# Layer 1's modulation: from dot products on VectorE to matrix products on TensorE

### What is the reference?

```python
def _modulation(cond, w_mod, b_mod):
    m = jax.nn.silu(cond) @ w_mod + b_mod
    return jnp.split(m[:, None, :], 6, axis=-1)
...
for l in range(DEPTH):
    sh1, sc1, g1, sh2, sc2, g2 = _modulation(cond, w_mod[l], b_mod[l])
    h = _rmsnorm(x, norm1[l]) * (1 + sc1) + sh1
    mix, s_f, s_b = _token_mixer(h, ...)      # gated linear attention and a Fourier branch
    x = x + g1 * mix
    h = _rmsnorm(x, norm2[l]) * (1 + sc2) + sh2
    x = x + g2 * _peer(h, ...)                # 128 of 16384 experts for each token, gathered
```

### What does the change do?

All 24 blocks of layer 1 are made on TensorE, with the weights as the stationary operand and the two conditioning vectors as two moving columns: 16 matmuls a block. Six blocks stand behind the first six state steps of each of the four heads of the latents in layer 0. Their weights, 24 MB in 1 MB blocks, come through the ring of slots. VectorE adds the bias in one instruction. The late conditioning and all of layer 1's dot products are gone. At the start ScalarE makes the sigmoid of the broadcast conditioning with Exp, Ln and Exp, where VectorE had an addition and a reciprocal.

```diff
@@ -103,6 +104,8 @@
                 gla += [("v", l, s, h), ("r", l, s, h), ("u", l, s, h)]
+                if (l, s) == (0, LAT):
+                    gla += [("mod_next", h * MOD_PER_HEAD + j) for j in range(MOD_PER_HEAD)]
                 if h < HEADS - 1:
@@ -113,8 +116,8 @@
 FILLS = fill_order()
-MOD_ROWS = [(l, j) for l in range(DEPTH) for j in range(MODS) if l > 0 or j >= MOD_FIRST]
-MOD_EARLY, MOD_UNDER_CTX, MOD_BEFORE_QUERIES = MODS // 3 - MOD_FIRST, 28, 36
+MOD_ROWS = range(MOD_FIRST, MODS)
+MOD_EARLY = MODS // 3 - MOD_FIRST
 FILL = {what: n for n, what in enumerate(FILLS)}
...
@@ -313,8 +313,10 @@
     out["vectors"] = np.concatenate([a.reshape(-1, P).T for a in head + layers], 1)
-    out["w_mod_first"] = chunks(f["w_mod"], WCOLS)[0, :MOD_FIRST]
-    out["w_mod_turned"] = f["w_mod"].transpose(0, 2, 1).reshape(DEPTH, MODS, 2, P, D).transpose(0, 1, 3, 2, 4)
+    w_mod = chunks(f["w_mod"], WCOLS)
+    out["w_mod_first"] = w_mod[0, :MOD_FIRST]
+    out["w_mod_next"] = w_mod[1]
+    out["w_mod_turned"] = f["w_mod"][0].T.reshape(MODS, 2, P, D).transpose(0, 2, 1, 3)
     out["cond_rows"] = np.broadcast_to(np.stack([f["c_ctx"].reshape(D), f["c"].reshape(D)]), (P, 2, D))
...
@@ -546,7 +543,7 @@
         s_crow, s_csig, s_mdot = sem("cond_rows_loaded"), sem("cond_rows_exp"), sem("mod_rows_dotted")
-        s_csil = sem("cond_rows_ready")
+        s_mn, s_mna = sem("next_mod_mm"), sem("next_mod_added")
         s_modw = [sem(f"mod_rows{i}_loaded") for i in range(MOD_RING)]
...
@@ -715,14 +712,10 @@
             pool.dma_start(crow[:, :, :], cond_rows).then_inc(s_crow, 16)
-            def load_mods(these, buffers):
-                for m in these:
-                    l, j = MOD_ROWS[m]
-                    if m >= MOD_RING and not MOD_UNDER_CTX <= m < MOD_UNDER_CTX + MOD_RING:
-                        hold(pool, s_mdot, m - MOD_RING + 1)
-                    pool.dma_start(buffers[m % MOD_RING][:, :, :], w_mod_turned[l, j]).then_inc(s_modw[m % MOD_RING], 16)
-
-            load_mods(range(MOD_UNDER_CTX), modw)
+            for m, j in enumerate(MOD_ROWS):
+                if m >= MOD_RING:
+                    hold(pool, s_mdot, m - MOD_RING + 1)
+                pool.dma_start(modw[m % MOD_RING][:, :, :], w_mod_turned[j]).then_inc(s_modw[m % MOD_RING], 16)
 
@@ -774,17 +767,8 @@
                 gather_context(l)
-                if l == 0:
-                    hold(pool, s_xu[CTX], 2)
-                    pool.dma_start(crow_late[:, :, :], cond_rows).then_inc(s_crow, 16)
-                    load_mods(range(MOD_UNDER_CTX, MOD_UNDER_CTX + 2), modw_late)
-                    hold(pool, s_csil, 2)
-                    load_mods(range(MOD_UNDER_CTX + 2, MOD_BEFORE_QUERIES + 1), modw_late)
                 hold(pool, s_x1[LAT], (l + 1) * KC)
-                load_keys(l, LAT, range(2))
-                if l == 0:
-                    load_mods(range(MOD_BEFORE_QUERIES + 1, len(MOD_ROWS)), modw_late)
-                load_keys(l, LAT, range(2, LATE_HEADS))
+                load_keys(l, LAT, range(LATE_HEADS))
                 hold(pool, s_x2[CTX], (l + 1) * KC)
@@ -815,6 +799,18 @@
                 last.then_inc(s_mod, 1)
+
+            def next_modulation(j):
+
+                if j == 0:
+                    pe.wait_ge(s_xnc, 1)
+                pe.wait_ge(*loaded(("mod_next", j)))
+                w = slot[slot_of(("mod_next", j))]
+                for q in range(2):
+                    at = 2 * (2 * j + q)
+                    for k in range(KC):
+                        last = mm(ps[1][:, at:at + 2], w[:, k, q * P:(q + 1) * P], scond[:, k, :], k == 0, k == KC - 1)
+                last.then_inc(s_mn, 1)
 
@@ -921,6 +917,8 @@
                         last.then_inc(s_ds, 1)
+                        if (l, s) == (0, LAT) and i < MOD_PER_HEAD:
+                            next_modulation(h * MOD_PER_HEAD + i)
 
@@ -1099,6 +1097,8 @@
                             pe.wait_ge(s_xu[CTX], 2 * (l + 1))
+                            if j == 1:
+                                pe.wait_ge(s_mna, 1)
                         for k in range(KC):
@@ -1421,11 +1421,6 @@
 
-            def late_conditions(at):
-                yield at(0.0)
-                act.wait_ge(s_crow, 32)
-                af(modw_late[0][:, :, :], crow_late[:, :, :], ACT.Exp, scale=-1.0).then_inc(s_csig, 1)
-
             def last_norm(s, at):
@@ -1437,14 +1432,17 @@
             act.wait_ge(s_crow, 16)
-            af(csig[:, :, :], crow[:, :, :], ACT.Exp, scale=-1.0).then_inc(s_csig, 1)
+            af(csig[:, :, :], crow[:, :, :], ACT.Exp, scale=-1.0)
+            act.drain()
+            af(csig[:, :, :], csig[:, :, :], ACT.Ln, bias=one[:, :])
+            act.drain()
+            af(csig[:, :, :], csig[:, :, :], ACT.Exp, scale=-1.0).then_inc(s_csig, 1)
             for j in range(MOD_FIRST):
...
             weave(mix(0, CTX, clock(0.0, 0.38)))
-            weave(mix(0, LAT, clock(85.0, 1.0)), context_queries(0, clock(0.0, 1.0)), context_sums(0),
-                  late_conditions(clock(MOD_LATE_US, 1.0)))
+            weave(mix(0, LAT, clock(85.0, 1.0)), context_queries(0, clock(0.0, 1.0)), context_sums(0))
             weave(latent_queries(0), latent_sums(0), mix(1, CTX, clock(310.0, 1.32)), context_queries(1, clock(LATE_CTX_US, 1.0)))
@@ -1482,19 +1480,18 @@
 
-                l, j = MOD_ROWS[m]
-                buffers, rows, unused = (modw, crow, products) if m < MOD_UNDER_CTX else (modw_late, crow_late, products_late)
+                l, j = 0, MOD_ROWS[m]
                 if i == 0:
...
                 dve.drain()
-                row = buffers[m % MOD_RING][:, i, :]
-                for q, result in ((0, unused[:, :]), (1, row)):
-                    last = v.tensor_tensor_reduce(result, row, rows[:, q, :], 1.0, 0.0, ALU.mult, ALU.add,
+                row = modw[m % MOD_RING][:, i, :]
+                for q, result in ((0, products[:, :]), (1, row)):
+                    last = v.tensor_tensor_reduce(result, row, crow[:, q, :], 1.0, 0.0, ALU.mult, ALU.add,
                                                   modT[l][:, 2 * j + i, q:q + 1])
...
                     if j % 8 == 7:
-                        first = 0 if (l, j) != (0, 7) else 2 * MOD_FIRST
+                        first = 0 if j != 7 else 2 * MOD_FIRST
                         chunks = slice(2 * j - 14 + first, 2 * j + 2)
@@ -1502,24 +1499,25 @@
 
-            def conditions(n, rows, exps):
-                dve.wait_ge(s_csig, n)
-                ts(exps[:, :, :], exps[:, :, :], 1.0, None, ALU.add)
+            def conditions():
+                dve.wait_ge(s_csig, 1)
+                tt(crow[:, :, :], crow[:, :, :], csig[:, :, :], ALU.mult)
                 dve.drain()
-                v.reciprocal(exps[:, :, :], exps[:, :, :])
-                dve.drain()
-                tt(rows[:, :, :], rows[:, :, :], exps[:, :, :], ALU.mult).then_inc(s_csil, 1)
-                dve.drain()
-
-            def late_conditions(at):
-                yield at(2.0)
-                conditions(2, crow_late, modw_late[0])
 
...
                         mod_rows(m, i)
+
+            def next_modulation(at):
+
+                yield at(0.0)
+                dve.wait_ge(s_mn, MODS)
+                tt(modT[1][:, :, :], ps[1][:, 0:4 * MODS].rearrange("p (n q) -> p n q", q=2),
+                   cols[1][:, 0:2 * MODS].unsqueeze(2).to_broadcast([P, 2 * MODS, 2]), ALU.add).then_inc(s_mna, 1)
+                for a in range(2):
+                    norm_scale(1, a)
 
@@ -1837,7 +1835,7 @@
             tt(scond[:, :, 1], scond[:, :, 1], cols0[:, 0:8], ALU.mult).then_inc(s_cond, 1)
-            conditions(1, crow, csig)
+            conditions()
             for m in range(MOD_EARLY):
@@ -1846,12 +1844,10 @@
                     mod_rows(m, i)
-            weave(mix(0, CTX, clock(0.0, 0.38)), modulation(range(MOD_EARLY, MOD_UNDER_CTX), clock(-5.0, 3.6)))
+            weave(mix(0, CTX, clock(0.0, 0.38)), modulation(range(MOD_EARLY, len(MOD_ROWS)), clock(-5.0, 3.6)))
             weave(mix(0, LAT, clock(85.0, 1.0)), context_choices(0, clock(0.0, 1.0)), context_sums(0),
-                  late_conditions(clock(MOD_LATE_US, 1.0)),
-                  modulation(range(MOD_UNDER_CTX, MOD_BEFORE_QUERIES), clock(MOD_LATE_US + 6.0, 2.7)))
-            weave(latent_sums(0), modulation(range(MOD_BEFORE_QUERIES, len(MOD_ROWS)), clock(0.0, 2.7)),
-                  mix(1, CTX, clock(310.0, 1.32)), context_choices(1, clock(LATE_CTX_US, 1.0)))
+                  next_modulation(clock(85.0 + FOURIER_US, 1.0)))
+            weave(latent_sums(0), mix(1, CTX, clock(310.0, 1.32)), context_choices(1, clock(LATE_CTX_US, 1.0)))
             weave(mix(1, LAT, clock(85.0, 1.0)), context_sums(1))
```

More of the change, by code:

```diff
@@ L93 @@
 MOD_RING = 3
+MOD_PER_HEAD = MODS // HEADS
 def fill_order():
@@ L285 @@
                 int((LATE_CTX_US - 10.0 - LAT_AT) / LAT_PLACE): h for h in range(PH) if h != 1}
-MOD_LATE_US = ctx_place(0, PICKS + LAG) + 14.0
 class Area:
```

(10 more changed lines are left out.)

### What did one profiled run look like?

One profiled execution on the slowest core, in us unless ns is written; L12 is line 12 of the kernel. 1 busy time (PEld: TensorE's weight loads), 2 busy tenths in 40 slices (PEclk: granted clock), 3 DMA queues, 4 the chain that ended last, 5 costly groups with the idle time before them and its releaser, 6 DMA issues.

```text
span 4697.6 us, 44029 instructions
## 1 busy us (share of the span) xinstructions
PE 3877.9 (83%) x11544; PEld 1869.1 (40%) x11544; DVE 3065.3 (65%) x6695; ACT 1730.0 (37%) x4320; POOL 1971.9 (42%) x1618
## 2 busy tenths in 40 slices
PE   5798779979988878888787689899997777777776
PEld 3675444434433333344352345444442222222222
DVE  8727888786576656655667767781456766666654
ACT  2433332313344444454334234231244333333333
POOL 0000556502344344433444434560245556555663
PEclk8799889989999999989999899899999999999999
DMA  8662879957999999999999766892599999999997
GB/s 311 222 210 97 298 277 389 355 205 286 375 410 394 384 384 398 397 397 386 408 392 384 264 232 227 314 375 85 229 366 405 414 421 421 417 412 413 421 413 310
DMA packets 278457, 1585.54 MB, mean 338 GB/s; under 512 B 31296, under 2 KB 38976, under 8 KB 130112
## 3 DMA queue, kind: packets, MB, share of 16 engines
q0 software_dynamic: 229344, 1394.71, 74.6%
q1 hardware_dynamic: 44256, 183.81, 10.5%
q10 hardware_dynamic: 4608, 4.20, 0.3%
HBM read 1577.87 MB, written 4.72 MB: 337 GB/s over the span
## 4 chain that ended last, share of the span: by engine, by line
PE 36%; DMA 25%; issue 9%; DVE 8%; POOL 6%; ACT 5%; DVEq 3%; ACTq 1%; POOLq 0%
PE pair L795 34%; DMA uvbuf<-in_expert_uv,idx_lat 18%; DMA uvbuf_slot<-in_expert_uv,idx_lat 4%; POOL uvbuf L767 4%; ACT L1175 2%; POOL uvbuf_slot L767 2%; DVE acc L1790 1%; DVE uvbuf L1741 1%; DMA uvbuf_low<-in_expert_uv,idx_lat 1%; PE pair L931 1%; ACT diag L1175 1%; DVE ubuf_ctx L1741 1%; DVEq L1784 1%; PE pair L936 1%; DMA vbuf_ctx<-in_expert_v,idx_ctx 1%
## 5 line engine op out<-in xcount | busy, mean ns | idle before, releaser
L795 PE MATMUL pair<-uvbuf,diag 128*128 128x512 f32 x3240 | 1580.3, 625 | 394.8 <-ACT diag L1175 393.4
L767 POOL DMA_INDIRECT uvbuf<-in_expert_uv,idx_lat x810 | 1046.6, 1292 | 1186.0 <-PE pair L795 890.2
L1741 DVE CUSTOM_DVE_ANT_0 uvbuf<-hT,uvbuf 128x1024 f32<-128x1024 f32 x593 | 725.2, 1224 | 592.3 <-DMA uvbuf<-in_expert_uv,idx_lat 580.7
L795 PEld LDWEIGHTS pair<-uvbuf,diag 128*128 128x128 f32 x3240 | 593.9, 197 | 1293.1 <-issue 1279.7
L1175 ACT ACTIVATE gel_lat<-araw_lat 128x1 f32<-128x1 f32 x1024 | 205.1, 200 | 1201.0 <-DVE araw_lat L1741 1197.9
L795 PE MATMUL pair<-hT,slot 128*128 128x512 f32 (+1 forms) x2048 | 575.9, 440 | 21.3 <-DVE hT L1474 15.6
L1175 ACT ACTIVATE diag<-cst,coef_lat 128x128 f32<-128x128 f32 x1024 | 411.2, 402 | 319.6 <-PE pair L795 260.9
L741 POOL DMA_INDIRECT ubuf_ctx<-in_expert_u,idx_ctx x256 | 294.4, 1150 | 487.2 <-DVE araw L1741 307.0
L1175 ACT ACT_TABLE_LOAD x322 | 413.1, 1283 | 45.8 <-DVE mT_lat L1638 15.3
L795 PEld LDWEIGHTS pair<-hT,slot 128*128 128x128 f32 x2048 | 317.4, 195 | 276.9 <-issue 266.4
L795 PE MATMUL pair<-uvbuf_slot,diag 128*128 128x512 f32 x656 | 318.4, 610 | 95.0 <-ACT diag L1175 94.9
(11 more groups left out here) (324 smaller groups left out, 3667.1 us busy)
## 6 DMA issues: line engine op xcount, KB each, us to landing
slot<-in_w_query SPq DMA_DIRECT2D x32, 1024.0 KB, 4.9
modw<-in_w_mod_turned POOLq DMA_DIRECT2D x28, 1024.0 KB, 5.7
slot<-in_w_qk SPq DMA_DIRECT2D x16, 1024.0 KB, 5.8
slot<-in_w_v SPq DMA_DIRECT2D x16, 1024.0 KB, 6.1
slot<-in_w_r SPq DMA_DIRECT2D x16, 1024.0 KB, 7.8
wraw<-in_w_zg SPq DMA_DIRECT2D x32, 512.0 KB, 6.6
wraw<-in_w_zf SPq DMA_DIRECT2D x32, 512.0 KB, 6.7
wraw<-in_w_gla_out SPq DMA_DIRECT2D x32, 512.0 KB, 6.7
```

The source lines that it names most:

```text
L767: pool.indirect_dma_start(uv[buffer][:, :, :].rearrange("p a d -> p (a d)"), None, uv_rows, bass.IndirectOffsetOnAxis(ap=peer[LAT].idx[:, ...
L795: return pe.matmul(out, lhsT, rhs, start=first, stop=last)
L1741: v.tensor_tensor_reduce(rows_of, x, rows_of, 1.0, 0.0, ALU.mult, ALU.add, result).then_inc(done, 1)
```

### How fast was the old version?

| what | before |
|---|---|
| median of 3 runs | 4695.69 us |
| runs | 4691.6 to 4696.73 us |
| span of the profiled execution | 4697.6 us |
| TensorE matmuls busy | 3877.9 us (83%) |
| VectorE busy | 3065.3 us (65%) |
| ScalarE busy | 1730.0 us (37%) |
| GpSimd busy | 1971.9 us (42%) |
| mean DMA rate | 338 GB/s |
| chain that ended last: TensorE, DMA, VectorE, ScalarE | 36%, 25%, 8%, 5% |

### Did it help?

The edit cost 1.8% of the run time.

| what | before | after |
|---|---|---|
| median | 4693.92 us | 4779.39 us |
| span of the profiled execution | 4697.6 us | 4778.3 us |
| VectorE busy | 3065.3 us | 2923.5 us |
| TensorE matmuls busy | 3877.9 us | 4035.7 us |
| TensorE matmuls | 11544 | 12312 |

The kernel became slower: the ratio is 1.0176, with a 95% interval of 1.0161 to 1.0190. Both medians in the table are of four runs; of those of the kernel after, three lie between 4777.2 and 4780.06 us (median 4778.71), and the fourth was disturbed (5763.09 us), so that the ratio leaves it out. VectorE lost 142 us of work, as meant, and the end came 81 us later (by the spans).

A forecast was written before the change was run, and what follows sets the result against it. Four stretches with different limits: VectorE paces the context's mixer, TensorE's products the stage of the later blocks, gathers the later stages. Gains of 20, 8, 18 and 5 us against costs of 7 and 8 gave -36 us: 4660 us, range 4630 to 4693.

The forecast's parts named there:

- A block nearly fits the gap of a state step: Latents' state steps: each new block nearly fits TensorE's idle 2.2 to 2.4 us; 0.3 us charged a block, +7 us.
- The 24 MB of transfers: Weights of the new blocks, beside the context's gathers and through the ring that also brings the next head's weights: +8 us.
- The late sigmoid's wait: After the context's sums: TensorE's idle 18.34 us, while the late sigmoid holds VectorE, goes: -18 us.
- The context's mixer: VectorE sets the pace there; 39 us of layer 1's dot products leave, half counted on the path: -20 us.
- the early sigmoid: Kernel start: VectorE loses a 12.95 us reciprocal and an addition, ScalarE gains two passes and table loads: -8 us.
- The sixteen later blocks: 78 us of VectorE work removed where TensorE's products pace the stage; first expert gathers come forward by little: -5 us.
- The strongest way to a slower end: Two-column matmuls cost twice dense ones, transfers push context's gathers some 50 us: about 4745 us; slower by over 0.2%: 0.11.

### Why was the prediction wrong?

The forecast was 36 us faster, 4660 us; the time was 4779 us, 85 us slower than before. The main cause is TensorE's granted clock behind the new matmuls: with two moving columns it fell to 0.50 (1.2 GHz), a block took 6.98 us, and the kernel took 4779 us; with 96 moving columns and everything else alike the clock stayed at 1.00 (2.4 GHz), a block took 3.81 us, and the kernel took 4694 us. A run that left out the blocks and their transfers took 4670 us. The lower clock thus costs 85 us of the 109 us that the blocks cost; the other 24 us are the blocks at full clock. The loss stands where the blocks stand: the changed kernel was 9.2 us ahead of the kernel before at the first state step, 100.6 us behind after the last head's steps, and 81.5 us behind at the latents' queries, close to the 81 us by which its span is longer. Against the blocks' cost stand 30 us of gains, so even at full clock the change would not have been measurably faster (a ratio of 0.9991 to the kernel before, with an interval of 0.9980 to 1.0002).

- **A block nearly fits the gap of a state step, +7 us.** Each block was priced at about 1.95 us, to be done in a gap of 2.2 to 2.4 us, and 0.3 us of it was charged. This is the step that failed, in three ways. First, the price was read as "sixteen dense matmuls took 1.95 us" from a row marked x16. Those were 8 matmuls, two directions by four tiles: each f32 matmul is two instructions here, and the row counts instructions. A block is 32, and took 3.73 us at full clock (117 ns each). Secondly, the gaps of 2.2 to 2.4 us were four of one head: over the four heads the 24 places for a block had 36.7 us of gaps, 1.5 us each on average. Thirdly, the price came from a row at a granted clock of 1.00 (479.6 to 481.4 us), while the steps right behind it, in the kernel before, ran at 0.57, and what the blocks would do to the clock was not asked. Left at full clock, the blocks still stretched the steps of the four heads from 80 us to 112 us, and the kernel ended 24 us behind the run without them; at the clock that they got, 0.54 to 0.56 over a head's steps, the steps took 188 us.
- **The 24 MB of transfers, +8 us.** At most about 2 us: with all transfers and an eighth of the matmuls the kernel took 4672.4 us, without either 4670.5 us, a difference within the spread of the runs. The ring and the gathers had room.
- **The late sigmoid's wait, -18 us.** As forecast. In the run without blocks the first copy of the latents' queries came 29.6 us earlier than before, of which 10.0 us were already there when TensorE began the latents' merged product (935.3 us before, 925.3 in that run); the remaining 19.6 us are that wait of 18.34 us and little more.
- **The context's mixer, -20 us, and the early sigmoid, -8 us.** Together 10 us instead of 28. With ScalarE finishing the sigmoid, the first dot product began at 18.8 us instead of 26.2, 7.4 us earlier, but VectorE then stood 3.0 us waiting for TensorE's first four blocks, and the first normalised rows came 4.2 us earlier (48.9 to 44.7 us; 5.2 us in the run without blocks). That leaves some 5 us for the context's mixer. There 39 us of dot products had mostly filled VectorE's waits for other engines: a share of 84 us in 95 did not make VectorE the limit. Counting half of them on the path was a guess.
- **The sixteen later blocks, -5 us.** Nothing beyond that wait: the first gather of the latents' experts came 29.5 us earlier in the run without blocks, as much as the queries' copy did.

So the gains were 30 us where 51 were forecast, and the costs 109 where 15 were. The strongest way to a slower end that was named (4745 us) came nearer in size, but not by its mechanism. It had a two-column matmul cost twice a dense one. At full clock it cost about the same (3.73 us for 16, against 1.95 us for 8), and only at half clock nearly twice as much (6.98 us). The rest of its loss, some 50 us, it put on the gathers, which cost nothing measurable, instead of on the clock.

On the two levels the Trainium skill bears, in "TensorE: Matmul & The Clock Gate", section "What's actually happening": it tells of a gate that passes half or all of the 2.4 GHz pulses by how busy TensorE has been recently. This case's trace agrees on the levels, 0.50 and 1.00. That the profile shows TensorE busy did not keep the clock up here: it fell while the timeline showed TensorE without an idle row from 388 to 433 us.

The same page of the Trainium skill, section "LDWEIGHTS (loading the stationary operand)", gives columns divided by 1.2 in ns, by which 128 columns would take an estimated 107 ns. The trace is near it at full clock, with 117 ns an instruction, and at twice that at half clock, with 218 ns (6.98 us by 32).

### What carries over to other kernels?

A matmul with few moving columns is no cheaper than one with many, where each comes with a weight load of its own: at one clock a block took 3.73 us with 2 columns and 3.81 us with 96. It can also lower the clock: read the granted clock of the stretch that it goes into, and price it at both levels. Where such a product must be, try letting surplus columns move with it: 96 instead of 2 took 85 us off this kernel; no number between them was run. Add up the gaps that new work is to fill instead of reading a few of them. Before a row's count is taken as a count of operations, find one line of code whose number is known and compare.

### What did the runs show of the hardware that was not expected?

Busy and clock part ways. In the stretch of 34 us within the first head's steps TensorE was shown busy for 33.9 us, its weight loads for 30.5, and the granted clock was 0.50; with 96 moving columns a stretch of 28 us showed 27.4 and 24.3 us at 1.00. The steps of the kernel before, where TensorE was busy for 7.4 of 20 us, had 0.57. The higher clock also helped the steps' own products: over the four heads they took 29.3 us in the run without blocks, where the clock in the steps was 0.57 to 0.66, and 19.7 us in the run with 96 columns.
